# A hybrid decoder step on one core: SyncE instead of GpSimd issues the load of the transposed token block in the attention steps

**Profiler page.** One profiled execution on the slowest core, in us unless ns is written; L12 is line 12 of the kernel. 1 busy time (PEld: TensorE's weight loads), 2 busy tenths in 40 slices (PEclk: granted clock), 3 DMA queues, 4 the chain that ended last, 5 costly groups with the idle time before them and its releaser, 6 DMA issues.

```text
span 1880.2 us, 28839 instructions
## 1 busy us (share of the span) xinstructions
PE 1713.1 (91%) x9030; PEld 1443.9 (77%) x9030; DVE 1220.8 (65%) x1694; ACT 882.5 (47%) x1449; POOL 309.2 (16%) x391
## 2 busy tenths in 40 slices
PE   4899999999999999999999898289999999999955
PEld 4789998788788878877867687278888888888832
DVE  6411210678778767777782433878898898898817
ACT  4322221444435434434421222258877877877723
POOL 3200000221321322231220111011010010010025
PEclk9889999999999999999997899589999999999978
DMA  6379523324523433434359225389999999999854
GB/s 210 114 237 283 184 76 96 125 76 147 163 78 123 142 118 104 157 105 147 119 174 334 92 102 200 144 291 416 412 415 411 412 416 414 413 414 411 322 212 189
DMA packets 183314, 422.92 MB, mean 225 GB/s; under 512 B 24976, under 2 KB 123168, under 8 KB 158424
## 3 DMA queue, kind: packets, MB, share of 16 engines
q1 hardware_dynamic: 129776, 321.93, 46.6%
q0 software_dynamic: 20048, 69.06, 10.4%
q10 hardware_dynamic: 33408, 30.94, 4.7%
HBM read 354.83 MB, written 78.55 MB: 230 GB/s over the span
## 4 chain that ended last, share of the span: by engine, by line
PE 78%; issue 6%; DVE 5%; DMA 4%; SPq 3%; POOL 2%; ACT 1%; POOLq 0%; DVEq 0%; ACTq 0%
PE PS L1966 18%; PE PS L1968 18%; PE PS L1967 18%; PE PS L2007 3%; PE PS L2009 3%; PE PS L2008 3%; PE PS L2272 2%; DMA hT_hl<-hl_dram 2%; SPq L640 2%; PE PS L2065 2%; PE PS L2110 1%; PE PS L2109 1%; PE PS L2140 1%; PE PS L2150 1%; PE PS L2091 1%
## 5 line engine op out<-in xcount | busy, mean ns | idle before, releaser
L1835 DVE TENSOR_TENSOR wm_lo<-raw,wm_hi 128x2048 fp32r<-128x2048 f32 x192 | 434.3, 2290 | 71.4 <-ACT wm_hi L1327 66.7
L1327 ACT CAST wm_hi<-raw 128x2048 fp32r<-128x2048 f32 x192 | 363.4, 1912 | 75.3 <-PE PS L1968 45.9
L1966 PE MATMUL PS<-w_hi,hT_hl 128*128 128x512 f32 (+1 forms) x584 | 233.8, 400 | 16.1 <-DMA hT_hl<-hl_dram 10.3
L1967 PE MATMUL PS<-w_lo,hT_hl 128*128 128x512 f32 (+1 forms) x584 | 227.6, 390 | 0.0
L1968 PE MATMUL PS<-w_hi,hT_hl 128*128 128x512 f32 (+1 forms) x584 | 227.4, 389 | 0.0
L1966 PE MATMUL PS<-wm_hi,xT_hi 128*128 128x512 f32 x512 | 204.4, 399 | 3.0 <-DVE xT_lo L1897 3.0
L1968 PE MATMUL PS<-wm_hi,xT_lo 128*128 128x512 f32 x512 | 201.3, 393 | 0.0
L1967 PE MATMUL PS<-wm_lo,xT_hi 128*128 128x512 f32 x512 | 200.8, 392 | 0.0
L2007 PE MATMUL PS<-xa_hi,wn 128*128 128x384 f32 (+1 forms) x480 | 156.7, 326 | 2.2 <-ACT ev L1087 1.9
L2009 PE MATMUL PS<-xa_hi,wn 128*128 128x384 f32 (+1 forms) x480 | 155.7, 324 | 0.0
L2008 PE MATMUL PS<-xa_lo,wn 128*128 128x384 f32 (+1 forms) x480 | 155.6, 324 | 0.0
(11 more groups left out here) (344 smaller groups left out, 3398.4 us busy)
## 6 DMA issues: line engine op xcount, KB each, us to landing
raw<-in_w_gate SPq DMA_DIRECT2D x64, 1024.0 KB, 6.8
raw<-in_w_up SPq DMA_DIRECT2D x64, 1024.0 KB, 7.5
raw<-in_w_down SPq DMA_DIRECT2D x64, 1024.0 KB, 8.3
hT_hl<-hl_dram POOLq DMA_DIRECT2D x70, 512.0 KB, 5.7
braw<-in_w_in SPq DMA_DIRECT2D x16, 1024.0 KB, 6.2
obuf_dram<-yb ACTq DMA_DIRECT2D x32, 512.0 KB, 8.2
nd_dram<-ev ACTq DMA_DIRECT2D x72, 192.0 KB, 3.3
nd<-nd_dram SPq DMA_DIRECT2D x36, 384.0 KB, 4.2
```

The costliest lines, as they stand in the source:

```text
L1327: act.copy(wm_hi[:, j], raw[:, j]).then_inc(m_hi[j // 4], 1)
L1835: dve.tensor_tensor(wm_lo[:, j], raw[:, j], BF(wm_hi[:, j]), ALU.subtract).then_inc(m_lo[j // 4], 1)
L1966: pe.matmul(out, x_hi, w_hi_, start=start, stop=False)
L1967: pe.matmul(out, x_hi, w_lo_, start=False, stop=False)
```

**Starting point.**

| what | us |
|---|---|
| median of 3 runs (lowest, highest) | 1882.89 (1879.58, 1886.69) |
| the profiled execution, its own time | 1881.73 |
| its span, from the first to the last instruction | 1880.2 |
| PE busy in the span | 1713.1 |
| DVE, ACT, POOL busy in the span | 1220.8, 882.5, 309.2 |

**Task.**

```python
q_g, k_g, v_g, r_g, log_a, q_a, k_a, v_a, gate_a, gate_b = combined_projection(h, w_in, gk_up, gk_bias)
o_g, s_new = gla_run(q_g, k_g, v_g, log_a, s0, GLA_CHUNK, (-N_META) % GLA_CHUNK)   # gated linear attention
o_a = swa_prompt(q_a, k_a, v_a, rel_bias, sinks)                                   # window 128, with sinks
y_g = gla_output(o_g, r_g, gla_norm_g)
merged = sigmoid(gate_a) * y_g + sigmoid(gate_b) * o_a
h1 = layer_norm(ALPHA * h + merged @ w_out, ln1_g, ln1_b)
h2 = layer_norm(ALPHA * h1 + hier_moe(h1, ...), ln2_g, ln2_b)                      # 32 experts, top 2
```

**Change tried.** SP takes over the loads of `hT_hl`. In SP's order the load of step n stands right behind `nd_load` of step n and ahead of `ka_load` of step n, with the same wait for `b_gg` of step n-2. For a group's first step it stands behind `nd_load` of that step, ahead of the wait for `b_bs` and the bias loads. POOL no longer has it. Ahead of the attention steps SP waits once for the stores of `hl_dram` (`e_hl`), as POOL does in `stageN_done`. The tiles, their sizes and their number of buffers stay as they were.

```diff
+        def hT_load(b, s, n):                      # SP
+
+            if n >= 2:
+                sp.wait_ge(b_gg, upto(n - 2))
+            for i in range(2):
+                sp.dma_start(BF(hT_hl[s][:, i]), hl_dram[b, i]).then_inc(b_hp[s], 16)
...
         for k in range(3):
             sp.wait_ge(n_sto[k], 16 * (len(stores) // 3))
+        sp.wait_ge(e_hl, 16 * 2 * NB)
         nd_load(0, 0, 0, 0)
         nd_load(0, 1, 1, 1)
         ka_load(0, 0, 0, 0)
...
                 if b > 1:
                     nd_load(g, b, s, n0 + b)
+                hT_load(b, s, n0 + b)
                 ka_load(g, b, s, n0 + b)
...
             if g + 1 < G:
                 nd_load(g + 1, 0, (g + 1) % 2, n0 + 9)
+                hT_load(0, (g + 1) % 2, n0 + 9)
                 sp.wait_ge(b_bs, upto(n0 + 8))
...
-        def hT_load(b, s, n):                      # POOL
-            if not (isinstance(n, int) and n < 2):
-                wait_apart(pool, b_gg, upto(n - 2))
-            for i in range(2):
-                pool.dma_start(hT_hl[s][:, i], hl_dram[ds(b, 1), i].rearrange("o p n -> p (o n)")).then_inc(b_hp[s], 16)
...
             def step(n, b, s, uses, first):
-                if not (isinstance(n, int) and n == G * NB - 1):
-                    hT_load((b + 1) % NB if isinstance(b, int) else b + 1, 1 - s, n + 1)
                 if first:
```

**Forecast.** PE was taken to set the pace, stopped nearly only by the late `hT_hl` load. Gains of 16.1 + 6.1 + 1.9 + 1.2 = 25.3 us from 1881.73 gave 1856.4, forecast as 1857.5 for the runs' median, range 1853.5 to 1868.

**Effect.** The edit saved 1.2% of the run time.

The changed kernel takes 1860.36 us in the median of 4 runs (1858.32 to 1862.28), the kernel before 1884.39 us in the median of 4 (1879.58 to 1886.69, one run more than was shown ahead). The ratio is 0.9878 with a 95% interval of 0.9856 to 0.99: faster by 1.2%, 24.0 us between the medians. The forecast was 1857.5 us with 1853.5 to 1868, and a ratio of 1857.5 / 1882.89 = 0.9865.

What follows compares the result with a forecast made beforehand.

Steps and rivals of the forecast that it cites:

- the transfer is not slow; POOL asks for it late: At the worst wait, POOL issues the block at its step's tail (495.28); the transfer takes 5.49 us, product starts at 501.62.
- Idle time, clock and refill: Attention steps: 16.1 us of PE waits removed, 6.1 from four stretches back at full clock, 1.9 from ten shorter waits' refill.
- the eight named "issue": At L1966, eight PE waits (5.8 us) put down to "issue", counted to the same `hT_hl` load as six others (10.3 us).
- The start: Attention's opening: the first `nd` lands sooner once POOL's 1 MB load no longer precedes it; 1.2 us taken, 0 to 1.9.
- SP and POOL: Each step: SP's two added issues, 0.7 to 1.1 us, fit inside its wait; POOL's 1.1 us saved is worth nothing.
- DVE: At a group's second scores, DVE's 5.03 us idle shrinks to under 1 us as PE gets 4.4 us back; just fits.
- the rival of a partial gain: Waits at groups' first steps move to DVE or ACT, at L2092 or the PSUM copy: 12.5 us less gain, 1870; chance 0.14.
- It changes nothing: Block loads land as late wherever issued, since the bytes are late; only POOL's covered issuing is saved: 1882.9 us; chance 0.06.
- Slower: Keys (`ka`) get stuck behind the block's load; with 1 us lost in each of 35 steps, 1892 us; chance 0.03.
- the stages behind attention start from its last products and shift with them: Behind attention: later stages move earlier by the whole 25.3 us gain, with no loss of their own.

**Why the prediction was right, and where it was not.**

*The cause.* The step "the transfer is not slow; POOL asks for it late" held. The moment of the issue decides, with either engine: 594.1 us of steps for POOL at an early moment, 594.6 for SP at an early one, 602.2 and 615.7 for SP at two late ones, and 617.2 for POOL at its old one.

*Idle time, clock and refill.* Forecast together 16.1 + 6.1 + 1.9 = 24.1 us, measured 595.82 - 571.98 = 23.84. That the two agree to 0.3 us is partly luck, since the steps of the kernel before scatter by more, from 614.7 to 623.4 us. All 14 waits went, the eight named "issue" with the six named after the block, so reading them as one was right. The granted clock is 1.00 in the 34 steps where it was 0.99. The run with three moved loads supports counting the clock: 9.6 us less idle time gave 14.0 us.

*The start.* Forecast 1.2 us, measured 1.01. Behind it are a larger gain and a loss: the wait ahead of the first scores fell from 4.3 to 2.1 us, and the one ahead of the linear attention's first products rose from 4.0 to 5.0, since the gate still waited for the norm's weight. The larger gain does come from the place of the first block: with POOL's load ahead of the first narrow rows, early or not, the first scores begin 6.8 to 7.5 us behind the issue of those rows in all six profiles, and with SP's behind them 4.8 to 5.0 in six (4.1 in the one with another order at the start).

*SP and POOL.* Two issues take 0.80 us (forecast 0.7 to 1.1), and SP's wait ahead of the keys was shortened, not gone: 276.1 us, with 108.0 now ahead of the block, for 422.7. POOL's freed time was worth nothing in the steps, as forecast, and the run that took it away again shows it.

*DVE.* It was to keep under 1 us of its 5.03 us at a group's second scores; it kept none. PE's waits at the transposes of the probabilities rose by half a microsecond in total. That far the rival of a partial gain was true, and no further.

*The rivals.* "It changes nothing" assumed that the bytes would be late wherever they were issued from. The block lands sooner instead, in 4.3 us for 5.7. With POOL at an early moment it is 4.2, so it is not the engine. What the runs point to are the neighbours: at the new moment inside a group no narrow rows and no large load go out beside it, and in the two late runs, where the narrow rows go out within 1.5 us of it, it takes 5.0 and 5.4. The Trainium skill, "DMA: Bandwidth & Descriptors", section "Issuing engines are not separate DMA queues", says that transfers run on the same 16 DMA engines whichever engine starts them; with 594.1 and 594.6 us the runs agree, and the gain came from the time of the issue. The same page's section "Specifications" gives about 1 us to the first byte on POOL's path and about 0.6 on SP's; the medians of 4.2 and 4.3 us from issue to landing show no such lead for SP here, and for this kernel the measurement decides. "Slower" did not come: at the start of the second group the keys took 2.0 to 2.1 us to land, with the block right behind them, and PE waits for scores nowhere behind the first step.

*The step that missed* is "the stages behind attention start from its last products and shift with them". They do start from them, but in this profile they took 7.6 us longer, and in three profiles of the changed kernel 4.2 us longer on average than in four of the kernel before (939.5 for 935.3). The forecast took that part as fixed. Of the 4.2 us, 2.5 are the change's own, at the end of the program, in every profile. The other 1.7 scatter. In this profile 4.8 us were lost by the end of the products with the states (L2172 starts 45.8 us behind the last scores before, L2174 50.5 after), where PE is busy throughout and the granted clock is 0.75 to 0.94 from one execution to the next; whether the change has a part in that stays open. A loss of 4.2 us is more than the miss of 2.9 (1860.4 for 1857.5), so the total came that near by some luck: in the averages of the same profiles SP's first narrow rows go out 2.0 us earlier (319.2 for 321.2), in the stage ahead of attention, for which the forecast has no term.

**What to carry to other kernels.**

A load that is late by a microsecond or two in a loop whose bound engine is otherwise full is paid in every pass in which it is late, and here it was paid twice behind the four longest waits (1.8 to 2.9 us), where the clock fell: look at what the issuing engine does just before the issue, and move the issue to the event that frees the buffer. In these steps the issuing engine mattered only through its order of work: SP fits because it has nothing else to issue at that event, and POOL did as well once its issue stood earlier. Before trusting the sum of such gains, profile the kernel several times and look at the stages behind: there 4.2 of some 24 us went again, 2.5 of them for good.

**What the runs showed of the hardware that was not expected.**

The edge is sharp: with the block issued 2.3 us behind the scores there were four waits and 602.2 us of steps; at 3.0 us, with the narrow rows ahead of it, fifteen waits and 615.7. PE can be busy for all of a stretch and still run at the lower clock, 1.2 GHz, for part of it: 26.83 of 26.83 us busy at a granted clock of 0.81 in the products with the states, in either kernel, and 26.65 at 0.94 in another execution of the same program. And the end of the program goes with what POOL issued long before: 7.0 us from its last addition to the end of the span with the two transfers a step, 9.6 without.
